# A hybrid decoder block on one core: two low weight parts of the first expert item go to GpSimd, and the expert bias products go behind the first chunk's high-token products

## The edit

VectorE no longer makes the low parts of chunks 8 and 9 of the first item; GpSimd makes them with the same operation, behind its wait for VectorE's chunk 7 and ahead of the gather of the second item's tokens. VectorE waits for chunk 9 before it makes chunk 10. In `gate_up` the four bias products come after the eight products of the first chunk with the tokens' high part; the first of these products now opens the sums. The waits for the clamps stand before each pair of banks of these products, the wait for the tokens' low part behind the bias products, and the function's head waits for the high part instead.

```diff
--- before.py
+++ after.py
@@ -519,10 +519,10 @@
             act.wait_ge(e_used, chunk_number(i, m) + 1)
             nc.scalar.activation(mhi[split_slot(m)][:], mraw[:, raw_slot(m), :], ACT.Copy).then_inc(e_h, 1)
 
-        def weights_lo(dve, i, m):
-            dve.wait_ge(e_h, chunk_number(i, m) + 1)
-            nc.vector.tensor_tensor(mlo[split_slot(m)][:], mraw[:, raw_slot(m), :],
-                                    mhi[split_slot(m)][:].bitcast(F32), ALU.subtract).then_inc(e_l, 1)
+        def weights_lo(eng, i, m):
+            eng.wait_ge(e_h, chunk_number(i, m) + 1)
+            eng.tensor_tensor(mlo[split_slot(m)][:], mraw[:, raw_slot(m), :],
+                              mhi[split_slot(m)][:].bitcast(F32), ALU.subtract).then_inc(e_l, 1)
 
         HALVES = (slice(0, GT), slice(GT, KD))
         TURN_HIDDEN_AFTER = 2
@@ -920,6 +920,9 @@
                         nc.gpsimd.indirect_dma_start(slot_weight, None, w_d, bass.IndirectOffsetOnAxis(ap=now[:, 2:3], axis=0),
                                                      bounds_check=SEQ * TOPK - 1, oob_is_err=False).then_inc(s_ws, 16)
 
+                    pool.wait_ge(e_l, chunk_number(-1, 7) + 1)
+                    for m in (8, 9):
+                        weights_lo(pool, -1, m)
                     pool.wait_ge(s_store, 16 * TT)
                     pool.wait_ge(s_index, 1)
                     nc.gpsimd.indirect_dma_start(xg[:], None, xn2_d, bass.IndirectOffsetOnAxis(ap=index[:, 1:2], axis=0),
@@ -1835,7 +1838,6 @@
                                                         op0=ALU.mult, op1=ALU.add))
                     link(nc.vector.tensor_scalar(tok4, row, -float(SEQ * TOPK), None, ALU.add))
 
-                    weights_lo(dve, -1, 8)
                     nc.vector.tensor_tensor(slot_is[:], iota[:, 0:P].unsqueeze(1).to_broadcast([P, K4, P]),
                                             within.unsqueeze(2).to_broadcast([P, K4, P]), ALU.is_equal).then_inc(s_hot, 1)
                     for n in range(K4):
@@ -1847,7 +1849,7 @@
                     link(nc.vector.tensor_copy(target[:], target_f[:, :]))
 
                     nc.vector.tensor_scalar(index[:, 0:ITEMS], target[:], 2, None, ALU.logical_shift_right).then_inc(s_index, 1)
-                    weights_lo(dve, -1, 9)
+                    dve.wait_ge(e_l, chunk_number(-1, 9) + 1)
                     weights_lo(dve, -1, 10)
                     dve.wait_ge(s_ex4, 1)
                     link(nc.vector.tensor_reduce(weight_sums[:, 0:TT], by_tile(ex4), AX, ALU.add))
@@ -2404,12 +2406,8 @@
 
                     def gate_up(i, m0, first=False):
                         pe.wait_ge(s_exp2, i + 1)
-                        for n in range(4):
-                            if not first and n % 2 == 0:
-                                pe.wait_ge((s_gate, s_up)[n // 2], i)
-                            pe.matmul(gate_up_bank[:, n, :], expert[:, :], bias[:, n * GW:(n + 1) * GW], start=True, stop=False)
                         if not first:
-                            pe.wait_ge(s_gl, i)
+                            pe.wait_ge(s_gh, i)
                         for k in range(KD):
                             m = m0 + k
                             if first and k % GT == 0:
@@ -2427,8 +2425,16 @@
                             else:
                                 pe.wait_ge(e_l, chunk_number(i - 1, m) + 1)
                                 for n in range(4):
-                                    pe.matmul(gate_up_bank[:, n, :], xgT_hi[:, k, :], w_hi[:, n, :], start=False, stop=False)
+                                    if k == 0 and not first and n % 2 == 0:
+                                        pe.wait_ge((s_gate, s_up)[n // 2], i)
+                                    pe.matmul(gate_up_bank[:, n, :], xgT_hi[:, k, :], w_hi[:, n, :], start=(k == 0), stop=False)
                                     pe.matmul(gate_up_bank[:, n, :], xgT_hi[:, k, :], w_lo[:, n, :], start=False, stop=False)
+                                if k == 0:
+                                    for n in range(4):
+                                        pe.matmul(gate_up_bank[:, n, :], expert[:, :], bias[:, n * GW:(n + 1) * GW],
+                                                  start=False, stop=False)
+                                    if not first:
+                                        pe.wait_ge(s_gl, i)
                                 if first and k == INDEX_WITHIN:
                                     index_products()
                                 for n in range(4):
```

## The computation

```python
logits = xf @ w_router + b_router
top_vals, top_idx = lax.top_k(logits, TOP_K)          # 4 of 32
top_w = softmax(top_vals)
...
def expert_block(args):                                # a block of 128 slots of one expert
    xb, e = args
    gu = xb @ w_gate_up[e] + b_gate_up[e]              # 1024 -> 2048
    gate = jnp.minimum(gu[:, :D_FF], SWIGLU_LIMIT)
    up = jnp.clip(gu[:, D_FF:], -SWIGLU_LIMIT, SWIGLU_LIMIT)
    hid = (up + 1.0) * gate * jax.nn.sigmoid(SWIGLU_ALPHA * gate)
    return hid @ w_down[e] + b_down[e]                 # 1024 -> 1024
...
out = zeros.at[tok_sorted].add(y_sorted * w_sorted[:, None])
```

## The kernel as it stood

| what | value |
|---|---|
| median of 3 runs | 1815.6 us (1815.59 to 1816.55) |
| the profiled execution: its own time / span | 1815.51 us / 1813.4 us |
| granted TensorE clock, mean | 0.998 |
| TensorE busy | 1787.1 us, 99% |
| VectorE busy | 1448.7 us, 80% |
| ScalarE busy | 1101.4 us, 61% |
| GpSimd busy | 709.4 us, 39% |
| VectorE, all low parts of the experts' weights (L524) | 905.3 us in 384 |
| the chain that ended last: TensorE's share | 92% |

### One profiled run, no edit

The page is one execution under the profiler, slowest core; times in us unless marked ns, Lnnn a source line. Parts: engine busy times, 40 slices in busy tenths (PEclk is TensorE's granted clock), DMA queues, the critical chain, the costliest instruction groups (busy, mean ns, idle before and its releaser), DMA issues.

```text
span 1813.4 us, 23883 instructions
## 1 busy us (share of the span) xinstructions
PE 1787.1 (99%) x8584; PEld 1492.0 (82%) x8584; DVE 1448.7 (80%) x1074; ACT 1101.4 (61%) x901; POOL 709.4 (39%) x392
## 2 busy tenths in 40 slices
PE   8999999999999999999999999999999999999997
PEld 6888888898888887888888888888888888888885
DVE  4336667774334689999999999999999999999997
ACT  4223563343332357777777777777777777777774
POOL 1000102430000015645654665466456546645653
PEclk9999999999999999999999999999999999999999
DMA  5223424014442659999999999999999999999996
GB/s 188 94 93 106 166 78 140 18 31 163 151 129 93 237 192 344 384 371 389 369 376 380 378 377 375 385 376 373 377 381 375 371 388 372 379 375 387 369 367 217
DMA packets 126912, 503.90 MB, mean 278 GB/s; under 512 B 25192, under 2 KB 25400, under 8 KB 93780
## 3 DMA queue, kind: packets, MB, share of 16 engines
q1 hardware_dynamic: 114400, 478.57, 68.7%
q0 software_dynamic: 10128, 24.40, 5.8%
q10 hardware_dynamic: 2340, 0.33, 0.1%
HBM read 485.66 MB, written 26.26 MB: 282 GB/s over the span
## 4 chain that ended last, share of the span: by engine, by line
PE 92%; DVE 4%; ACT 2%; issue 1%; DMA 1%; POOL 0%; SPq 0%; DVEq 0%; POOLq 0%; ACTq 0%
PE PB L2430 12%; PE PB L2431 12%; PE PB L2435 12%; PE PB L2337 11%; PE PB L2447 6%; PE PB L2450 6%; PE PB L2448 6%; PE PB L1997 4%; PE PB L1999 4%; PE PB L1998 4%; PE PB L2130 3%; PE PB L2410 2%; PE PB L2402 1%; PE PB L2396 1%; DVE mlo L524 1%
## 5 line engine op out<-in xcount | busy, mean ns | idle before, releaser
L524 DVE TENSOR_TENSOR mlo<-mraw,mhi 128x2048 fp32r<-128x2048 f32 x384 | 905.3, 2395 | 50.8 <-ACT mhi L520 50.4
L520 ACT ACTIVATE mhi<-mraw 128x2048 fp32r<-128x2048 f32 x384 | 718.9, 1912 | 108.4 <-PE PB L2435 106.2
L2430 PE MATMUL PB<-mhi,xgT_hi 128*128 128x512 f32 x1012 | 397.3, 393 | 1.4 <-DVE mlo L524 1.0
L2431 PE MATMUL PB<-mlo,xgT_hi 128*128 128x512 f32 x1012 | 394.5, 390 | 0.0
L2435 PE MATMUL PB<-mhi,xgT_lo 128*128 128x512 f32 x1012 | 270.8, 389 | 0.0
L902 POOL TENSOR_TENSOR glu<-glu 128x1024 f32<-128x1024 f32 x31 | 76.4, 2466 | 437.6 <-DVE glu L1871 437.6
L2430 PEld LDWEIGHTS PB<-mhi,xgT_hi 128*128 128x128 f32 x1012 | 190.0, 188 | 41.5 <-DVE mlo L524 1.4
L2435 PEld LDWEIGHTS PB<-mhi,xgT_lo 128*128 128x128 f32 x1012 | 189.9, 188 | 39.7
L2431 PEld LDWEIGHTS PB<-mlo,xgT_hi 128*128 128x128 f32 x1012 | 190.2, 188 | 38.9
L2447 PE MATMUL PB<-mhi,hT_hi 128*128 128x512 f32 x496 | 195.8, 395 | 0.0
L2448 PE MATMUL PB<-mlo,hT_hi 128*128 128x512 f32 x496 | 193.1, 389 | 0.0
(11 more groups left out here) (378 smaller groups left out, 2768.2 us busy)
## 6 DMA issues: line engine op xcount, KB each, us to landing
mraw<-in_w_gate_up_dram SPq DMA_DIRECT2D x256, 1024.0 KB, 9.4
mraw<-in_w_down_dram SPq DMA_DIRECT2D x128, 1024.0 KB, 7.3
raw<-in_w_in_dram SPq DMA_DIRECT2D x27, 1024.0 KB, 5.0
qkvT<-in_w_in_dram SPq DMA_DIRECT2D x7, 1024.0 KB, 5.1
qkvT<-in_w_o_gdn_dram SPq DMA_DIRECT2D x4, 1024.0 KB, 5.0
qkvT<-in_w_o_sconv_dram SPq DMA_DIRECT2D x4, 1024.0 KB, 5.0
qkvT<-in_w_mix_out_dram SPq DMA_DIRECT2D x4, 1024.0 KB, 5.1
qkvT<-in_x_dram SPq DMA_DIRECT2D x4, 512.0 KB, 5.1
```

What stands on the lines that cost most here:

```text
L520: nc.scalar.activation(mhi[split_slot(m)][:], mraw[:, raw_slot(m), :], ACT.Copy).then_inc(e_h, 1)
L524: nc.vector.tensor_tensor(mlo[split_slot(m)][:], mraw[:, raw_slot(m), :], mhi[split_slot(m)][:].bitcast(F32), ALU.subtract).then_inc(e_l, 1)
L2430: pe.matmul(gate_up_bank[:, n, :], xgT_hi[:, k, :], w_hi[:, n, :], start=False, stop=False)
L2431: pe.matmul(gate_up_bank[:, n, :], xgT_hi[:, k, :], w_lo[:, n, :], start=False, stop=False)
```

## Forecast, written ahead of the run

TensorE, 99% busy, was taken to bound the kernel. The clamp's delay of about 5.5 us, added to 1815.6 us and rounded down a little, gave 1820.8 us, range 1815.0 to 1822.6 us.

## On the chip

Run time went up by 1.1%.

The changed kernel takes 1835.58 us (median of 4 runs, 1834.68 to 1838.02), beside 1815.59 us before on the same chip: 1.011 times as long, with a 95% interval of 1.0097 to 1.0123. It is slower by 20 us, where 1820.8 us was forecast with a range that ended at 1822.6.

What follows compares the result with a forecast made beforehand.

Steps and rivals of the forecast that it cites:

- the four bias products (0.9 us) go into the clamp wait; on TensorE's side that brings about 1.1 us: First expert item: the moved bias products fill TensorE's wait around the clamp (some 1.6 us), bringing about 1.1 us.
- a row of the loop's beginning: Profile row near 717 us: two VectorE low parts took 5.78 us instead of 4.5 beside GpSimd's product of 2.41 us.
- VectorE works on almost without a pause up to TensorE's wait of 1.0 us for a low part (near 721 us), and that wait gives the gain back: From the clamp on VectorE hardly pauses; the later 1.0 us wait gives back what the moved bias products brought.
- the sum: Forecast total: 1815.6 us plus 5.5 us for the late clamp, rounded down a little to 1820.8 us.
- the one-hots stand behind GpSimd, and TensorE's index products come 6.4 us late: First item: one-hots wait until 666.1, small ones end near 677.2 instead of 670.7; index products end 6.4 us late.
- 5.5 us were forecast: First item's clamp: index products 6.4 us late, less the 0.5 us wait for the low part, make it about 5.5 us late.
- a bound on gains: TensorE's waits in the first item and behind it total 2.9 us, so a 0.2% gain (3.6 us) is hardly available.

## Looking back

### Why the prediction was wrong

**What decided the outcome.** The main cost, 12.8 of the 20 us, comes from the bias products, which were forecast to bring a little, and 11.2 us of the 20 are lost in the expert loop. Run alone, their move made the kernel 12.8 us slower (1828.84 us beside 1816.04), at 35.80 us per item instead of 35.41. TensorE used to run the four bias products (0.93 us, no weights needed) at the head of every item while the low part of the item's first chunk was being finished. That low part is late by 1.3 us in every item, as GpSimd's product for the hidden rows holds up VectorE just ahead of it. With the bias products behind the first products, TensorE arrives 0.93 us earlier than before, and its weight loads stand 0.51 us. Two runs that kept the move and took only this wait away brought the time back to within 1 us of the kernel before: with four products that need just the high part in front, 1817.07 us; with GpSimd's product started behind the low part, 1816.58 us. The other 6.9 us come from the two low parts on GpSimd: with `gate_up` left as it was, they alone made it 1822.89 us.

**Step that failed: "the four bias products (0.9 us) go into the clamp wait; on TensorE's side that brings about 1.1 us".** The prediction looked at the one place where there was a wait to fill, between the first and the second item, and put the cost in the loop at nothing, since no wait stood there. But `gate_up` runs 31 more times after the first item, and a place without a wait may have little slack: in the loop it was about half a microsecond (0.93 us taken away, 0.39 us lost per item), less than what was taken from it. The prediction even rested on a row of the loop's beginning in which two low parts took 5.78 us instead of 4.5 because of GpSimd's product, and used it for the first item alone. The gain was mis-sized too. The time from the turn of the second item's tokens until both the bias products and the wait for the first product were behind TensorE went from 684.82 - 680.74 = 4.1 us to 690.11 - 687.77 + 0.93 = 3.3 us, 0.8 us instead of 1.1.

**Half right: VectorE works on almost without a pause up to TensorE's wait of 1.0 us for a low part (near 721 us), and that wait gives the gain back.** The gain was indeed worth nothing there, but more than the gain was lost. The wait grew from 0.95 to 1.90 us, and the bias products, which had stood ahead of it, now followed behind it: 0.93 us more. And the first item's own bias products had run while its tokens' low part was made; behind the move TensorE stood 0.7 us for that low part first. With the bias products' move alone the second item's tokens were turned 1.0 us later than before, and the second turn of hidden rows came 2.0 us late (both without 0.36 us by which that run was late before the experts began). So the move lost 2 us up to there, where the sum had it at zero.

**Right in its mechanism: the one-hots stand behind GpSimd, and TensorE's index products come 6.4 us late.** They ended at 677.3 us instead of 670.9. The order was another than forecast: GpSimd's first operation was issued at 662.5, not 661.5, and the big one-hot slipped in ahead of it. So the small one-hots paid, and in the run with only the two low parts on GpSimd two operations of 16 elements per partition did. The end was the same, because each time two GpSimd operations of 4.6 us passed ahead of the last one-hot; that the delay came out at the forecast 6.4 us although the order it was worked out from was another is in part luck. The Trainium skill, page "SBUF — State Buffer", section "SBUF: two separate sides", calls this an exclusive lock: whichever starts first, the GpSimd operation or a VectorE operation in a 2-port mode or with two SBUF inputs (this one only against a GpSimd operation that reads SBUF), has the shared ports for its whole length, and the other is blocked. The runs agree: an operation of 16 elements per partition took 4.5 us instead of 0.17, and the low part of the tokens, which takes one input from PSUM, ran its usual 1.22 us beside GpSimd's product.

**Missing in the first item: the clock.** After TensorE's pause of 2.4 us ahead of the index products the granted clock fell to 0.5, its lower level of 1.2 GHz, and came back near 680 us. The four products with the tokens' low part, merged, took 2.02 us instead of 1.16. From the end of the index products to the first low-weight products of the next chunk it was 681.41 - 677.34 = 4.1 us; at full clock and without a wait it is twelve products of 0.23 us, 2.7 us: 1.3 us lost. The clamp began 6.8 us late (688.04 instead of 681.21), where 5.5 us were forecast. GpSimd's two low parts alone cost 6.9 us, where the prediction had 5.5 for the whole change.

**The range.** Its upper end, 1822.6 us, just held the first item's cost (1815.6 + 6.9 = 1822.5) but nothing for the loop, which had been given no cost. As a bound on gains the sum was sound (TensorE's waits from the first item to 722 us were 2.9 us, and 3.7 us with those near the kernel's end); as a bound on losses it was not one.

### What to carry to other kernels

Where an edit sits in a function that a loop calls, cost it at the loop's head and not only at the wait that it is to fill: for each place ask how long after its need each operand arrives if the covering work is taken away, and multiply by the turns. A full engine with no wait shows that its operands come in time, not by how much; here the slack was half a microsecond, and 0.39 us per item over 29 items cost 11.2 us. Moving VectorE's work to GpSimd did not relieve VectorE here, as both read SBUF: count it as GpSimd's full duration on VectorE's chain, and look for the small operations of that chain that will stand behind it.

### What the runs showed of the hardware that had not been expected

- A small VectorE operation can pay for a whole GpSimd operation: 128x16 elements took 4.53 and 4.50 us instead of 0.17, a one-hot of 128x128 4.64 us instead of 0.34, a cast of 128x128 3.92 us instead of 0.23. With GpSimd's second operation waiting, one VectorE operation got through between the two each time.
- A `tensor_scalar` on 128x128 float32 (0.34 us, about what the same shape takes from PSUM, 0.35) stood behind GpSimd as well, though it is no faster than from PSUM, where a cast of the same shape from SBUF takes 0.23 us.
- A TensorE pause of 2.4 us was followed by half clock for some 6 us, one of 4.0 us by half clock until about 682 us, and one of 2.55 us (with GpSimd's second low part started behind the one-hots) by half clock from 689 to 695 us. Pauses of 1.54 us (in that same run) and 1.90 us (in the changed kernel, near 728 us) were not: the granted clock stayed at 1.00.
